# One weight block of the last expert job laid out in three parts on the partitions of five DMA engines

**Trace summary.** The page is one execution under the profiler, slowest core; times in us unless marked ns, Lnnn a source line. Parts: engine busy times, 40 slices in busy tenths (PEclk is TensorE's granted clock), DMA queues, the critical chain, the costliest instruction groups (busy, mean ns, idle before and its releaser), DMA issues.

```text
span 1834.3 us, 29684 instructions
## 1 busy us (share of the span) xinstructions
PE 1786.0 (97%) x12989; PEld 1099.1 (60%) x12989; DVE 804.3 (44%) x1132; ACT 578.3 (32%) x786; POOL 62.0 (3%) x160
## 2 busy tenths in 40 slices
PE   8999999999999999999999999999998999799987
PEld 7888788888888888788888433333332333233322
DVE  7877777655565677776774411101011010101002
ACT  6666654553434445674453100000000000000001
POOL 5300000000000021000000000000000000000000
PEclk9999999999999999999999999999999999999999
DMA  8445555455555555456546999999999999999996
GB/s 295 155 160 161 161 184 184 140 181 184 185 192 196 171 168 171 146 161 184 182 164 275 425 417 414 427 424 426 426 426 427 425 426 425 427 425 427 425 425 273
DMA packets 128656, 526.85 MB, mean 287 GB/s; under 512 B 7624, under 2 KB 31760, under 8 KB 105104
## 3 DMA queue, kind: packets, MB, share of 16 engines
q1 hardware_dynamic: 128000, 524.66, 74.7%
q10 hardware_dynamic: 528, 0.29, 0.1%
HBM read 523.88 MB, written 1.05 MB: 286 GB/s over the span
## 4 chain that ended last, share of the span: by engine, by line
PE 86%; DMA 12%; DVE 1%; ACT 0%; issue 0%; SPq 0%; DVEq 0%; ACTq 0%
PE bank L2728 21%; PE bank L2265 14%; PE bank L2267 14%; PE bank L2266 14%; DMA ring<-in_moe_w_gu 9%; PE bank L2771 7%; PE bank L2657 3%; PE bank L2778 3%; DMA ring<-in_moe_w_down 2%; PE bank L2313 2%; PE bank L2655 2%; PE bank L2833 1%; PE bank L2331 1%; PE bank L2353 1%; PE bank L2819 1%; PE bank L2681 0%
## 5 line engine op out<-in xcount | busy, mean ns | idle before, releaser
L2728 PE MATMUL bank<-ring,o_buf 128*32 128x384 f32 (+2 forms) x5256 | 490.0, 531 | 20.9 <-DMA ring<-in_moe_w_gu 20.9
L2265 PE MATMUL bank<-w_hi,stat 128*128 128x512 f32 (+1 forms) x1168 | 458.0, 392 | 0.5 <-DVE low_in_place L2200 0.5
L2267 PE MATMUL bank<-w_hi,stat 128*128 128x512 f32 (+1 forms) x1168 | 453.0, 388 | 0.0
L2266 PE MATMUL bank<-low_in_place,stat 128*128 128x512 f32 (+1 forms) x1168 | 452.9, 388 | 0.0
L1406 DVE TENSOR_TENSOR low_in_place<-raw,w_hi 128x2048 fp32r<-128x2048 f32 (+1 forms) x161 | 367.7, 2285 | 131.6 <-ACT w_hi L932 131.1
L2728 PEld LDWEIGHTS bank<-ring,o_buf 128*32 128x32 f32 x5256 | 168.6, 110 | 343.1 <-issue 307.4
L932 ACT ACTIVATE w_hi<-raw 128x2048 fp32r<-128x2048 f32 (+1 forms) x161 | 305.7, 1904 | 212.7 <-DMA raw<-in_dense_w_gu 60.1
L2265 PEld LDWEIGHTS bank<-w_hi,stat 128*128 128x128 f32 x1168 | 219.7, 188 | 50.0 <-issue 6.1
L2267 PEld LDWEIGHTS bank<-w_hi,stat 128*128 128x128 f32 x1168 | 219.5, 188 | 45.3
L2266 PEld LDWEIGHTS bank<-low_in_place,stat 128*128 128x128 f32 x1168 | 219.8, 188 | 42.7
L1969 DVE TENSOR_TENSOR heads_t<-bank,heads_t 128x512 f32<-128x512 f32 (+1 forms) x32 | 18.4, 616 | 337.8 <-PE bank L2728 337.8
(11 more groups left out here) (349 smaller groups left out, 1294.1 us busy)
## 6 DMA issues: line engine op xcount, KB each, us to landing
ring<-in_moe_w_gu SPq DMA_DIRECT2D x120, 1792.0 KB, 33.0
ring<-in_moe_w_down SPq DMA_DIRECT2D x55, 2048.0 KB, 37.5
raw<-in_w_in SPq DMA_DIRECT2D x55, 1024.0 KB, 4.9
raw<-in_dense_w_gu SPq DMA_DIRECT2D x28, 1024.0 KB, 5.0
raw<-in_w_xkv SPq DMA_DIRECT2D x16, 1024.0 KB, 5.2
raw<-in_dense_w_down SPq DMA_DIRECT2D x14, 1024.0 KB, 5.0
raw<-in_w_branch SPq DMA_DIRECT2D x8, 1024.0 KB, 4.9
raw<-in_w_branch SPq DMA_DIRECT2D x16, 512.0 KB, 6.1
```

What stands on the lines that cost most here:

```text
L2265: pe.matmul(dst, x_hi, wh, start=start, stop=False)
L2266: pe.matmul(dst, x_hi, wl, start=False, stop=False)
L2267: return pe.matmul(dst, x_lo, wh, start=False, stop=stop)
L2728: ins = pe.matmul(dst[rows_of(q), cols], x_t[:, g, k, :], w[:, q, :, :], start=(k == 0), stop=(k == KD - 1))
```

**Timings so far.**

| | us |
|---|---|
| median of three runs | 1837.34 |
| lowest, highest | 1834.76, 1839.05 |
| the profiled execution | 1835.96 |
| its span in the profile | 1834.3 |

**Reference program.**

```
def swiglu(h, w_gu, w_down):
    g, u = jnp.split(h @ w_gu, 2, axis=-1)
    return (jax.nn.silu(g) * u) @ w_down

for e in range(N_EXPERTS):
    out = out + gate[..., e:e + 1] * swiglu(h, w_gu[e], w_down[e])
```

**Modification.** Part 3 has 32 rows on partitions 0 to 15 and 32 to 47 (four of the five engines) and the last 16 rows on every fourth partition from 64 on, which the change's title calls rows over all engines. So an engine that had 8 rows of the block has 25 (four engines), 17 (one) or 1 (eleven), if a DMA's partitions go to engines as the change has it. The three parts stand one behind another in the ring, which gives the block three times its length there.

The block is loaded by 17 DMAs: eight with five partitions of two rows each (parts 1 and 2 together), eight with four partitions of one row each (part 3), and one for the last 16 rows. Before them seven small DMAs copy the tokens of this step from `x_t` to the same partitions in a new view `x_narrow` of `rt_area`, part by part (`move_rows`); partitions without a row stay zero from a memset on POOL. SP waits for `x_scaled` and for the memset before the copies. In `up_products` the step then has three passes per group and unit, one for each part, over 64, 64 and 128 partitions, that add up in PSUM. TensorE waits for the copies once. The ring's later blocks move, and with them what their loads wait for: step 15 waits until step 6 of the job is used (before: step 4), steps 16 to 22 until steps 7, 8, 9, 11, 12, 13 and 14 are used (before: 5, 6, 7, 9, 10, 11 and 12).

```diff
--- before.py
+++ after.py
@@ -69,6 +69,9 @@
 XW = [2048, 1536]
 ROWS = 4
 UP_TAIL = 3
+LANES = (5, 5, 4)
+EACH = 4
+NARROW = len(LANES)
 
 
 
@@ -138,6 +141,11 @@
     return 1024 * ROWS if step[0] == "d" else sum(XW)
 
 
+def narrow(j, o, jobs):
+
+    return isinstance(j, int) and (j, o) == (jobs - 1, 15)
+
+
 def plan_ring(job, jobs, straddle=True):
 
     pieces, freed_by, before, at = [], [], [], 0
@@ -145,7 +153,7 @@
         pieces.append([])
         freed_by.append([])
         for o, step in enumerate(job):
-            size = block_floats(step)
+            size = block_floats(step) * (NARROW if straddle and narrow(j, o, jobs) else 1)
             if not straddle and at + size > RING:
                 at = 0
             here = [(at, min(at + size, RING))] + ([(0, at + size - RING)] if at + size > RING else [])
@@ -350,6 +358,7 @@
         turned_rows = view(o_flat, 1280, GROUPS_X, KD, GROUP)
         hidden0_t = view(flat_mem, 0, GROUPS_X, slab(0) // GROUP, GROUP)
         hidden1_t = view(rvg[:, :, :, :].rearrange("p a t n -> p (a t n)"), 0, GROUPS_X, slab(1) // GROUP, GROUP)
+        x_narrow = view(rt_area, 0, NARROW, 2, GROUP)
         slot_of = sb("slot_of", [P, NT, 8])
         job_row = sb("job_row", [P, JOBS_MAX + 1])
         slot_now = sb("slot_now", [P, 2, NT, 2])
@@ -466,6 +475,8 @@
         ffn_hid = Signal(sem("ffn_hid"), units)
         ffn_tr = Signal(sem("ffn_tr"), units)
         x_scaled = sem("x_scaled")
+        narrow_zeroed = sem("narrow_zeroed")
+        narrow_moved = sem("narrow_moved")
         first_x_act = sem("first_x_act")
         first_x_dve = sem("first_x_dve")
         y_copied_act = sem("y_copied_act")
@@ -524,6 +535,8 @@
 
         def transfers(j, o):
 
+            if narrow(j, o, E):
+                return 2 * 2 * EACH + 1
             return 0 if by_row(j, o) else len(PIECES[j][o])
 
         def expert_in(j, o):
@@ -709,6 +722,10 @@
                         sp.wait_ge(block_used, opening_needs(o))
                 else:
                     sp.wait_ge(expert_used, expert_done(*FREED_BY[j][o]))
+                if narrow(j, o, E):
+                    move_rows(j, o)
+                    load_narrow(e, o, j)
+                    return
                 if by_row(j, o):
                     for n in range(ROWS):
                         to = ring_at(j, o, n * D)
@@ -718,6 +735,41 @@
                 for lo, hi in expert_pieces(j, o):
                     sp.dma_start(ring[:, lo:hi], expert_source(e, o)[:, at:at + hi - lo]).then_inc(expert_landed[o], 16)
                     at += hi - lo
+
+            def move_rows(j, o):
+
+                k = JOB[o][1]
+                sp.wait_ge(x_scaled, j)
+                sp.wait_ge(narrow_zeroed, 1)
+                at = 0
+                for n in range(NARROW):
+                    for h in range(2):
+                        rows = LANES[n] * EACH
+                        sp.dma_start(x_narrow[32 * h:32 * h + rows, n, :, :], x_t[at:at + rows, 0:2, k, :]).then_inc(narrow_moved, 16)
+                        at += rows
+                sp.dma_start(x_narrow[64:128:EACH, NARROW - 1, :, :], x_t[at:P, 0:2, k, :]).then_inc(narrow_moved, 16)
+
+            def load_narrow(e, o, j):
+
+                (lo, hi), = expert_pieces(j, o)
+                k, col = JOB[o][1], "gu".index(JOB[o][0]) * F
+                wide_rows, thin_rows = 2 * LANES[0] * EACH, 2 * LANES[2] * EACH
+
+                def source(first, count):
+                    return moe_w_gu[0, bass.ds(e, 1), k * P + first:k * P + first + count, col:col + F]
+
+                for h in range(2):
+                    for i in range(EACH):
+                        to, end, n = 32 * h + i, 32 * h + LANES[0] * EACH, LANES[0] * EACH
+                        rows = source(0, 2 * wide_rows).rearrange("a (s r) n -> r (a s) n", s=2)[n * h + i:n * h + n:EACH, :, :]
+                        sp.dma_start(ring[to:end:EACH, lo:lo + 2 * F].rearrange("p (s n) -> p s n", s=2), rows).then_inc(expert_landed[o], 16)
+                for h in range(2):
+                    for i in range(EACH):
+                        to, end, n = 32 * h + i, 32 * h + LANES[2] * EACH, LANES[2] * EACH
+                        rows = source(2 * wide_rows, thin_rows).rearrange("a r n -> r (a n)")[n * h + i:n * h + n:EACH, :]
+                        sp.dma_start(ring[to:end:EACH, lo + 2 * F:hi], rows).then_inc(expert_landed[o], 16)
+                rows = source(2 * wide_rows + thin_rows, P - 2 * wide_rows - thin_rows).rearrange("a r n -> r (a n)")
+                sp.dma_start(ring[64:128:EACH, lo + 2 * F:hi], rows).then_inc(expert_landed[o], 16)
 
             def opening_needs(o):
 
@@ -909,6 +961,7 @@
                              base=n * 2 * GROUP, channel_multiplier=0))
             settle()
             gp.tensor_copy(pair_slots, pair_slots.bitcast(I32)).then_inc(consts_ready, 1)
+            gp.memset(x_narrow, 0.0).then_inc(narrow_zeroed, 1)
 
             def slots_of_job(j):
                 gp.tensor_copy(slot_now[:, :, :, :], job_slots[:, :, :, bass.ds(j, 2)]).then_inc(slots_chosen, 1)
@@ -2718,6 +2771,15 @@
 
                 which, k = JOB[o]
                 dst = (gate_banks if which == "g" else up_banks)[g][v]
+                if narrow(j, o, E):
+                    at, cols = ring_at(j, o, 4 * v * UNIT), slice(0, slab(v))
+                    for n in range(NARROW):
+                        rows = slice(0, P if n == NARROW - 1 else P // 2)
+                        w = ring[rows, at + n * F:at + n * F + slab(v) * STRIPS].rearrange("p (b q c) -> p q b c", q=STRIPS, c=GROUP * ROWS)
+                        for q in range(STRIPS):
+                            ins = pe.matmul(dst[rows_of(q), cols], x_narrow[rows, n, g, :], w[:, q, :, :],
+                                            start=False, stop=(n == NARROW - 1))
+                    return ins
                 b, hi = 4 * v, 4 * v + slab(v) // P
                 while b < hi:
                     at = ring_at(j, o, b * UNIT)
@@ -2749,6 +2811,8 @@
                 for v in range(XUNITS):
                     for o in range(D0 - UP_TAIL, D0):
                         if v == 0:
+                            if narrow(j, o, E):
+                                pe.wait_ge(narrow_moved, 16 * (2 * NARROW + 1))
                             pe.wait_ge(expert_landed[o], expert_in(j, o))
                         for g in range(groups):
                             ins = up_products(j, o, g, v)
```

**Effect.** The edit hardly moved the run time (+0.27%).

The changed kernel took 1840.90 us in the median of nine runs (1839.11 to 1845.06); beside it the kernel before took 1835.39 (nine runs, 1834.69 to 1839.05). The ratio is 1.0027, interval 1.0018 to 1.0035: 5.0 us slower (3.3 to 6.4), by more than can be told from no change. A second series gave 1843.79 against 1836.68, ratio 1.0035 (1.0024 to 1.0046). The forecast was 1.4 us slower; its range, 1835 to 1846, holds the time. The profiled execution took 1839.77 us (span 1837.8), 3.8 more than that of before. It is one of the shorter of the nine; what the longer ones have more is told under a0.

The account below looks back on a forecast made before the run. The expert stage was taken as bound by its weight stream, TensorE's chain ending 1.6 us apart from it. TensorE's +2.3 and the clock's -0.9 gave +1.4 on 1837.34: 1838.7 us, range 1835 to 1846.

Parts of the forecast that it names:

- B's middle case: Loaded engines are among the middle three, not the five that lead: +4.5 us, to 1842; whole wrong-five rival 0.13.
- C's gaps: SP's full DMA queue delays the last up block; every microsecond of gap is one at the end; queue rival 0.13.
- steps 3 and 5: TensorE's chain behind the last up block: two added passes cost 6.1 us; the stream's earlier end is hidden, worth nothing.
- the slack of 1.6 us: TensorE's idle time before the sixth down block: stream and TensorE's chain end 1.6 us apart.
- Rival D: End of the last job: passes hidden, the stream alone sets the end; -1.7 us, to 1835.6; chance 0.10.
- C's long gap: Queue counts transfers, moves enter one by one, last up block in at 1795.2: +13.5, to 1851; queue rival 0.13.
- B's case of the slow eight: Loaded engines are among the slow eight: last up block in at 1795.7, end +14.0, to 1851; wrong-five rival 0.13.
- E's sign: Half the stream's share idle from 1812; rival: small transfers spread over all engines, no shift, +3.3, 1840.6, chance 0.05.
- step 1: Rows on DMA engines: eleven save 3.8 us, four get 9.2 more, one 4.9; loaded five taken as the leading five.
- step 2: Landing of the last up block: 1784.2 instead of 1785.94, 1.7 us earlier, with 0.6 for moves and a queue gap.
- step 4: TensorE's clock fall at 1787 to 1790 may stay away: between 0 and -1.7 us, taken as -0.9.
- step 3: TensorE behind the last up block: products over 64 partitions priced like 128 (589 against 592 ns); end +2.3 us.

Follow-up runs that it names:

- a0: The changed kernel, unaltered, run again beside the variants: 1843.79 us, ratio 1.0035 to the kernel before.
- e1: The changed kernel without the passes over parts 1 and 2, all transfers kept: 1835.13 us, ratio 0.9990.
- e2: The kernel before with the last up block's products in the last job done three times, transfers unchanged: 1840.40 us, ratio 1.0024.
- e2b: The kernel before with the last up block's products in the last job done twice, transfers unchanged: 1836.81 us, ratio 0.9999.
- e7: The changed kernel with all passes over 128 partitions, own semaphore for parts 1 and 2, their passes behind step 14, extra filling products: 1838.85 us, ratio 1.0011.
- e4: The changed kernel with two extra sets of unused products filling TensorE's waits behind steps 13 and 14 of the last job: 1840.33 us, ratio 1.0018.
- e5: The changed kernel with all three passes over 128 partitions, zeros on the upper 64 for parts 1 and 2: 1839.27 us, ratio 1.0015.
- e3: The changed kernel with unit 0's passes over parts 1 and 2 moved ahead of step 14, with their own semaphore: 1843.40 us, ratio 1.0039.
- e8: The kernel before with the last up block loaded by four DMAs over 85, 25, 2 and 16 partitions, no added pass: 1852.86 us, ratio 1.0087.
- e9: The kernel before with the last up block loaded by seven DMAs over 85, five times 8, and 3 partitions: 1851.50 us, ratio 1.0077.

**Why the prediction was right in kind and too small.**

The kernel became slower for the reason given, but 5.0 and 6.4 us in the two series stand against a forecast of 1.4. That the range holds the time is in part luck: its upper end, 1846, was drawn for other mechanisms (B's middle case, C's gaps). The prediction gave 0.38 to a slowdown of more than 3.7 us, which is what came, and 0.56 to none that can be told.

**Right: what sets the end (steps 3 and 5).** The added passes used up the slack of 1.6 us and the rest came out at the end: the last row of the table, e1 and e2 show it, each from its own side. Five of the forecast's signs are there: no DMA wait to the end, no idle time before the sixth down block, 0.94 of the engines until 1816, the first down load late (issued at 1776.41) with nobody waiting, and the block in before 1787. One is not: a quarter of the engines from 1816 to 1819 was forecast, and 0.65 worked. Rival D is out by e1 and e2, C's long gap and B's case of the slow eight by the landing (1785.34 in a0); E's sign, half of the engines idle from 1812 on, is absent.

**Right: the five engines (step 1).** The end of the stream shows the shift. By the Trainium skill (DMA: Bandwidth & Descriptors, "Why a DMA increments its semaphore by 16 and not by 1") a DMA over 5 partitions goes to the five lowest-numbered engines; the trace numbers no engine, and agrees in so far as the late eight are not among the loaded ones, since the block was in at 1785.34 (a0) and not near 1795.7. That the loaded five are the five that led, and none of the middle three, is not shown: B's middle case puts the block at 1786.2, the forecast at 1784.2, and it came between them.

**Wrong: step 2, the start of step 15 (+0.55 in place of -1.7).** The moves and the gap were given 0.6 us for the loaded engines alone. In fact the whole stream carried 372 GB/s for 20 us, 2.5 us of it lost, and the last up block was in 0.6 and 0.9 us earlier (1785.34 in a0, 1785.03 in e1), not 1.7. Step 14 came in later, by 0.36 us (a0) and 0.62 us (the first series' profile) counted from step 13, and it was not in the working at all: when the last up block lands earlier, the block ahead of it is what TensorE waits for. In the first series' profile its products at 0.50 took 1.64 us more and ended at 1786.49, and that, not the landing, set the start.

**Wrong: step 4, the clock.** The fall was put at 0 to -1.7, as a thing that could only be saved. In the first series' profile it came at step 14, behind a wait of 3.06 us, so nothing of it was saved, and in executions like a0's it lasted through unit 0: 10.93 against 5.77 us, 5.2 more. That is why the median lies above the profiled execution, as far as a0's trace and the mean clock of each execution can tell. The wait alone does not settle whether the clock falls: e2b waited 2.44 and 2.36 us, as long as the kernel before (2.43 and 2.37), and its clock stayed at 1.00.

**Wrong: the price of the passes over 64 partitions (step 3).** They were priced like passes over 128, by the earlier trace rows. For products of one height that holds, also here: groups over 64 follow each other at the pace of those over 128. What the rows could not show is the change from one height to the other: 0.86 us at full clock (e7 against e4). With what the clock adds it is what the medians show: a0 and the first series stand 3.7 and 2.2 us above e5 by their ratios.

Divided by ratios: two passes over all partitions +4.4 (e2), the shift with its cost in the stream -1.6 (e5 less e2), the mixed heights with their clock +2.2 or +3.7 (the two series less e5): together 5.0 or 6.5. They add up because each is the difference to the one ahead, so the sum is no check. Each term carries some 2 us of uncertainty: the passes are clear of it, the heights only against the second series, the shift is not.

What stays open: why the clock stayed low through unit 0 in a0 and rose at its start in the other profiled execution, with the same instructions, and how much of the clock's part is due to the half height. e5 shows that full height shortens the long executions; two traces (a0, e3) show a low clock over such products, and one shows 1.00 over them.

**What to carry to other kernels.**

Before moving load between DMA engines, ask what runs out next: here 1.6 us of slack stood against 6 us of added products, and a shift that worked could gain no more than that slack. Work out the block ahead of the one that you bring forward, too. Where some products of a run fill the array's rows only half, try them with zeros in the rest: here a run of one height was faster than one that alternates, at full clock and by more where TensorE had waited ahead of it.

**What the hardware showed unexpectedly.**

- A change of a product's height costs TensorE time: some 0.11 us for each change between 64 and 128 partitions (unit 1: 4.48 us with four changes, 4.05 without), while products over 64 and over 128 keep the same pace.
- Work without a gap did not always bring the clock back: in a0 it stayed at 0.50 through 10.93 us of products over 64 and 128 partitions by turns, and in e3 through 6.85 us of products over 64; both times it was 1.00 after products over 128 alone had followed. With zeros on the other 64 (e5) unit 0 took 5.74 us. The first series' profile has 1.00 over the products that a0 has at 0.50, so the height is not the whole cause.
- With a load over 85 partitions in one DMA the whole stream ran at half its rate, 199 against 427 GB/s, with all engines shown as busy (e8; 204 in e9, which has the same load).
- The small moves and narrow loads took 2.5 us from the stream over 20 us, but the 16 transfers on an engine did not each pay the 2.1 us of the earlier trace rows: that would have been 34 us.
